# Fill without an advance at a run's end, w_in loads behind their casts, and a later query load, in a hybrid decoder layer on eight cores

### What is the reference?

```python
h = modulate(x, sh1, sc1)                   # adaLN: mod = silu(c) @ w_ada + b_ada
q, k, v_a, z = jnp.split(h @ w_in[l], [D_ATTN, 2 * D_ATTN, 3 * D_ATTN], axis=-1)
# causal differential attention, 4 heads with two softmax maps of width 64 each:
#   a = (softmax(q1 k1^T) - lam * softmax(q2 k2^T)) v, then rms_norm
a = rms_norm(diff_attention(q, k, v_a, lam), subln_g[l]) * (1.0 - lam_init)
u, vs = jnp.split(jax.nn.gelu(z), 2, axis=-1)
g_out = spatial_gating(u, vs, ...)          # u * (W_s layer_norm(vs) + b)
mixed = jnp.concatenate([a, g_out], axis=-1) @ w_out[l]
x = layer_norm(DEEPNORM_ALPHA * x + (1.0 + g1) * mixed, ln1_g[l], ln1_b[l])
h = modulate(x, sh2, sc2)
f = (jax.nn.silu(h @ w_gate[l]) * (h @ w_up[l])) @ w_down[l]
x = layer_norm(DEEPNORM_ALPHA * x + (1.0 + g2) * f, ln2_g[l], ln2_b[l])
```

### What was edited?

Three edits. In `weave`, a unit that ends a run no longer lets 8 more of the fill's cost be given right behind it; the fill follows its even share alone. Only w_in halves 4 and 5 are still loaded with the small constants; each of the halves 6 to 9 is loaded at the step "wc" of the cast that frees its staging buffer. The load of a slot's queries back from HBM ("ql") moves from behind the store of the queries ("qst") to behind that slot's four gelu groups "zu" (for the slots where this comes after the second bound).

```diff
@@ weave @@
         out += unit
         due = total * (k + 1) / len(units)
-        if unit[-1][0] == "ep1":
-            due += 8
         while at < len(fill) and (given + cost(fill[at]) <= due or cost(fill[at]) == 0 or k == len(units) - 1):
@@ work_order @@
     for j in range(1, NSLOT):
-        order.insert(max(order.index(("qst", j)), order.index(("u", FIRST[j - 1] + 2))) + 1, ("ql", j))
+        order.insert(max(order.index(("zu", j, 3)), order.index(("u", FIRST[j - 1] + 2))) + 1, ("ql", j))
@@ sp_program @@
                     if tau == 0 and kc == 7:
                         small_loads()
-                        for s in range(4, 10):
+                        for s in range(4, 6):
                             wi_load(s)
                         for q in range(16, 20):
                             chunk_load(q)
+                elif kind == "wc":
+                    if step[1] + 2 < 10:
+                        wi_load(step[1] + 2)
                 elif kind == "kst":
```

### Where does the old version spend its time?

How to read it: one execution, slowest core, us unless ns; L and a number is a source line. 1 busy time by engine, 2 the same in 40 slices (tenths; PEclk the granted TensorE clock), 3 DMA queues, 4 the chain that set the end, 5 groups by cost and what they waited for, 6 DMA issues and landing times.

```text
span 2626.4 us, 56448 instructions; the slowest of 8 cores (2616.5 to 2626.4 us)
## 1 busy us (share of the span) xinstructions
PE 2393.1 (91%) x20428; PEld 1346.6 (51%) x20428; DVE 1302.1 (50%) x2634; ACT 1287.7 (49%) x1453; POOL 527.3 (20%) x392
## 2 busy tenths in 40 slices
PE   3678899999998899999999999999999999999896
PEld 1234455555555555555555555555555555555442
DVE  5165775674576445345445434454443344343564
ACT  1224455565565555555555555555555555554010
POOL 0021230221222130014005100500320050023054
PEclk9889999999999999999999999999999999999998
DMA  8866878879547545455553745555474455445342
GB/s 263 226 170 156 190 186 200 225 180 234 157 134 235 194 148 172 135 168 190 171 176 124 228 153 179 174 183 163 155 216 158 150 170 193 161 154 193 119 156 87
DMA packets 179781, 461.48 MB, mean 176 GB/s; under 512 B 17462, under 2 KB 54966, under 8 KB 159804
## 3 DMA queue, kind: packets, MB, share of 16 engines
q1 hardware_dynamic: 102908, 303.18, 36.1%
q10 hardware_dynamic: 73728, 135.30, 17.3%
q0 software_dynamic: 2880, 19.40, 5.0%
HBM read 431.07 MB, written 65.54 MB: 189 GB/s over the span
## 4 chain that ended last, share of the span: by engine, by line
PE 77%; DVE 9%; issue 5%; DMA 3%; ACT 3%; POOL 1%; ACTq 1%; SPq 1%; DVEq 0%; POOLq 0%
PE pst L880 22%; PE pst L759 17%; PE pst L891 11%; PE pst L740 10%; PE pst L861 4%; PE pst L811 3%; PE pst L818 2%; PE pst L839 2%; PE pst L825 2%; ACT PT L937 2%; PE pst L832 1%; PE pst L868 1%; DMA R<-w_ada 1%; DMA R<-w_in 1%; PE pst L731 1%
## 5 line engine op out<-in xcount | busy, mean ns | idle before, releaser
L937 ACT ACTIVATE PT<-pst 128x1024 bf16<-128x1024 f32 x1088 | 1050.2, 1022 | 690.2 <-PE pst L740 688.9
L880 PE MATMUL pst<-R 128*128 128x512 bf16 x2816 | 651.3, 380 | 27.3 <-DVE R L1215 15.1
L759 PE MATMUL pst<-Vr,PT 128*128 128x129 bf16 x8448 | 583.4, 222 | 6.1 <-DVE Ocp L1135 4.5
L759 PEld LDWEIGHTS pst<-Vr,PT 128*128 128x128 bf16 x8448 | 488.4, 98 | 122.8 <-issue 122.4
L880 PEld LDWEIGHTS pst<-R 128*128 128x128 bf16 x2816 | 264.5, 98 | 311.3 <-issue 40.2
L740 PE MATMUL pst<-QT,Kr 64*128 64x256 bf16 x4352 | 343.9, 274 | 26.3 <-ACT PT L937 25.0
L891 PE MATMUL pst<-R 128*128 128x512 bf16 x1408 | 326.4, 381 | 7.4 <-DMA R<-wd_b 4.9
L740 PEld LDWEIGHTS pst<-QT,Kr 64*128 64x128 bf16 x4352 | 167.7, 94 | 241.9 <-issue 222.2
L1215 DVE SCALAR_TENSOR_TENSOR R<-R,pst 128x512 f32<-128x512 f32 x176 | 120.8, 686 | 323.7 <-ACT R L998 323.6
L998 ACT ACTIVATE R<-pst 128x512 f32<-128x512 f32 x176 | 105.1, 597 | 239.6 <-PE pst L880 233.9
L1223 DVE SCALAR_TENSOR_TENSOR R<-R,pst 128x512 bf16<-128x512 f32 x176 | 121.0, 688 | 199.2 <-PE pst L880 197.4
(11 more groups left out here) (110 smaller groups left out, 2038.5 us busy)
## 6 DMA issues: line engine op xcount, KB each, us to landing
Vr<-Vs ACTq DMA_DIRECT2D x256, 260.0 KB, 4.9
Kr<-KTs ACTq DMA_DIRECT2D x256, 256.0 KB, 4.3
R<-wg_b SPq DMA_DIRECT2D x40, 1024.0 KB, 7.1
R<-wu_b SPq DMA_DIRECT2D x40, 1024.0 KB, 7.8
R<-xT SPq DMA_DIRECT2D x128, 256.0 KB, 10.3
R<-wd_b SPq DMA_DIRECT2D x32, 1024.0 KB, 8.2
R<-w_ada SPq DMA_DIRECT2D x48, 512.0 KB, 7.7
R<-wo_b SPq DMA_DIRECT2D x16, 1024.0 KB, 8.0
```

Of the source, the lines that this page charges most:

```text
L759: ins = e.matmul(out=Oacc(m, tb), lhsT=PT[n % 2][:, pair, m, t, tb * 128:(tb + 1) * 128], rhs=Vr[r][:, (starts[pair] + t) % 8, 0:129], sta ...
L880: ins = e.matmul(out=bk, lhsT=tile_of(wk, j, fg)[:, kc, fl * 128:(fl + 1) * 128], rhs=hT2[:, kc, :], start=(kc == 0), stop=(kc == 7))
L937: e.activation(out=dst, in_=src, func=AF.Exp, scale=0.125).then_inc(p_rdy, 1)
```

### What were the times without the change?

| | before |
|---|---|
| time, median of 3 (lowest, highest) | 2633.76 us (2632.44, 2743.88) |
| profiled execution: its time | 2627.93 us |
| profiled execution: span of the slowest core | 2626.4 us |
| PE busy | 2393.1 us, 91% |
| DVE, ACT busy | 1302.1 us, 50%; 1287.7 us, 49% |
| share of PE in the chain that ended last | 77% |
| PE busy in 80 to 120 us | 17.1 of 40 us |
| PE busy in 700 to 2300 us | 1537.0 of 1600 us |

### What happened to the run time?

Change in run time: +1.3%.

The kernel after took 2665.13 us (median of 5, 2662.54 to 2665.82) against 2632.44 us: ratio 1.0132, 95% interval 1.012 to 1.0144. It is 1.3% slower.

A forecast was written before the change was run, and what follows sets the result against it. The prediction took the kernel as bound by TensorE, with PE busy 91% of the span. From 2633.8 us it took 5 us for the start and 4 us for run ends: about 2625 us, 8 times in 10 between 2608 and 2641.

The forecast's parts named there:

- 5 us won in the start: Start: w_in loads at their casts let x loads go out some 25 us earlier; 12 us removed, 5 to 8 given back.
- 4 us at the run ends: Run ends, where the extra fill only moves: 7 us of exponential waits taken back, 3 us of new waits allowed.
- the sign of the forecast: Whole kernel: faster, 2633.8 to about 2625 us; within 2% 0.96, faster or slower by over 2% 0.02 each.
- the sum itself: Whole kernel: 2633.8 - 5 (start) - 4 (run ends), query load at 0, = about 2625 us.
- The worry named as the strongest way to a slower time: 64 run ends each cost PE some 0.3 us behind in-order VectorE, 19 us; start gives back its win: 2646 us.
- the 12.0 us wait: Start: PE waits 12.0 us for a copy out of PSUM behind the late x steps; this should vanish.
- 3 us of new waits: Run ends: accumulator copies, 0.76 us, should stay mostly covered by remaining fill and scores; 3 us of new waits allowed.
- 7 us of old ones: Run ends: units behind them no longer starved of fill; 7 of PE's 22.8 us waiting for exponentials taken back.
- The query load: Queries loaded later: SyncE is freed of one wait for a store, nothing waits for the load soon: 0.

### Why was the prediction wrong?

**The forecast** was 2625 us, 2608 to 2641, from 5 us won in the start and 4 us at the run ends. Measured: 2665.13 us against 2632.44 us.

**The main cause of the 33 us.** Two neighbouring cores (in some executions four) ran at a granted clock of 0.81 twice, for some 162 us each (1188 to 1350 and 1450 to 1612 us in the profile), and ended at 2661.0 and 2658.4 us, while the six others ended at 2603 to 2615 us, sooner than any core of the kernel before (2616 to 2626 us). By the weight loads in them, one for each matmul, 1120 against 1335 and 1202 against 1425 on a core of the same die at 2.4 GHz, they cost some 26 and 25 us. The metric is the slowest core, so a gain of some 13 us on six cores was turned into a loss of 33 us.

**Which edit.** With the fill edit alone, undisturbed executions took 2614 to 2622 us and five of ten had late pairs at 2638 to 2683 us. With the w_in and query edits alone the time was 2631.06 us, ratio 1.0003 (0.9992 to 1.0014), and none of eight had one. The kernel before had late pairs in 5 of 39, the kernel after in 5 of 5 at first, then, on two chips, in 1 of 6 and in 5 of 7. That all five executions of the first comparison had a late pair was in part chance. The undisturbed executions of the kernel after took 2615 to 2623 us, 10 to 15 us less than the kernel before beside them: on that side the sign of the forecast was right.

**The step that failed** was the sum itself: it priced waits and took it that the matmuls between them cost after the change what they cost before. The view of spans and clocks showed 0.979 to 0.984 on every core before, and the argument put at nothing, without a reason, that a pair of cores would be granted less; that term came to some 51 us on the slowest core.

**The worry named as the strongest way to a slower time** (run ends held up because VectorE is in order and behind) points to something real, in another size. VectorE's epilogue operations, 0.42 us alone, take 2.2 to 2.6 us beside GpSimd's operations of 1024 columns; with GpSimd's work cut to 8 columns the two that form the difference of the two maps (`t2b` and `dd` from `Ocp`) took at most 0.43 us, and none more than 1.4 us. Of the Trainium skill, "SBUF — State Buffer", "Who interferes with whom", states that a VectorE instruction with two SBUF inputs contends with a GpSimd instruction that reads SBUF; by that rule, the trace agrees. The long waits of PE aren't for the copied accumulators, though, but for a fill's copy out of PSUM behind three such operations: 4.27 and 4.78 us, where the kernel before waited 2.02 and 2.94 us.

**What sets off a stretch: not settled.** For: the two stretches of the kernel after and of the fill edit alone begin within some 10 us of such waits of 4.3 and 4.8 us, once PE's clock is back at 2.4 GHz, and in the kernel before with two inserted stalls of 15.7 and 6.2 us a pair went to 0.81 right behind the second (two of four executions had a late pair). Against: the same waits pass without a stretch on most cores, the stall of 15.7 us brought none on any core in the trace, and with GpSimd's work cut and eight inserted stalls of 2.6 to 8.9 us none of the eight brought one in the traced execution (two of ten had late pairs, as in two of thirteen of the kernel before beside it, and five of seven of the kernel after). That an even and dense flow is enough by itself is unlikely: the kernel with GpSimd's work cut had PE busy in 584.30 of 600 us, against 574.37 us, and no late pair in four executions, and the kernel before was as dense (575.56 us). A rival stays untested: GpSimd's wide work may matter by itself and not through the stalls, since the kernels without it had late pairs in 2 of 21 executions whatever their stalls, and those with it and the fill edit in 16 of 28. Shown is that the fill edit makes the stretches more frequent (late pairs in 16 of 28 executions with it and GpSimd's full work, in 5 of 47 without it, the runs with inserted stalls aside); that its longer stalls are how is only argued. Moving GpSimd's work away from the epilogues at full size, with the fill edit kept, wasn't tried.

**The start, forecast at 5 us won, gave nothing.** The forecast took 12 us of PE's waits away and gave 5 to 8 back, and both came so on the core that it was read from: the x loads went out sooner and the 12.0 us wait went, while the four w_in loads went out behind 2 MB of x and as much w_ada, the cast of one of them waited 14.39 us, a K copy behind it on ScalarE held PE for 14.23 us, and all waits for such copies grew from 12.1 to 19.6 us. What failed was to read the start from that one core, core 4. On the seven others the K copies had held PE for 3.0 to 5.9 us only, and came to 17.4 to 21.3 us, so 12 to 17 us were given back there against 6 to 13 us removed. From slot 0's first matmul to the first transposes the median core took 71.9 us before and 76.9 us with the w_in and query edits (core 4: 80.9 and 79.1 us), to the first score matmuls 106.8 and 107.6 us.

**Run ends: 3 us of new waits were allowed, 7 us of old ones taken back.** Waits for the copied accumulators went from 4.5 to 7.1 us, which is the 3 us. Waits of the score matmuls for the exponentials fell from 25.0 to 6.2 us in the whole kernel, 19 us and not 7. Here are the waits of PE in 300 to 2350 us on an undisturbed core of the kernel after (in total, times, longest):

```profile
PE pst L881 <- DVE R L1224: 14.7, 6, 4.8
PE pst L881 <- DVE R L1216: 10.3, 6, 2.8
PE pst L741 <- ACT PT L938: 3.8, 8, 1.3
```

In the kernel before these three were 4.7, 12.9 and 22.8 us. Units behind a run's end are no longer short of fill, and some 7 us of the 19 come back in the first two of these rows, behind VectorE. Most of the rest comes back in others: all waits in the view sum to 94.4 us before and 91.7 us on this core now. The undisturbed gain of the fill edit, 2629.2 - 2616.8 = 12 us, was forecast at 4; these rows don't account for it.

**The query load**, forecast at nothing, was measured only with the w_in edit: together they give 0.

### What carries over to other kernels?

Where the metric is the slowest of eight cores, look at the spans and granted clocks of all cores before any wait: six cores were 13 us sooner here while the number got 33 us worse. Take several executions, and more than one chip, for the same kernel had late pairs in five of five at one time and in one of six on chip 15. When a fill is made more even, ask what stands in the in-order engine behind it: waits above 4 us appeared where VectorE's short operations met GpSimd's long ones, and making those meet less is worth a try, since the kernel was 2% faster with that work of GpSimd left out. Look at more than the slowest core also in a stage that all cores pass: the waits of core 4 in the start weren't those of the seven others.

### What did the runs show of the hardware?

- A granted clock of 0.81 on two neighbouring cores (0 and 1, 2 and 3, and so on) while the two others of the die stay at 1.00: 1120 weight loads in 148 us instead of 1335. The five traced in mid-kernel were held for 161 to 163 us, as long on both cores, and then given back under the same load; one from the start of dense matmuls held until 349 us, between falls to 1.2 GHz. Of the Trainium skill, "TensorE: Matmul & The Clock Gate", Part 1, "Seeing it yourself", has a peak-current limiter that takes a whole die to 13/16 of the clock once a third core of it runs dense matmuls, and holds it while the load lasts. The level agrees; in these traces the extent (a pair) and the end (after 162 us, PE still busy) do not.
- VectorE's two-input operations of 256 columns took 2.2 to 2.6 us beside GpSimd's 1024-column operations of 2.3 to 2.5 us, and 0.42 us without: each ends about when GpSimd's ends.
- In 60 to 80 us of the kernel before, with the small constant loads of the start on the queue, the DMA engines were 97% busy at 132 GB/s (in the 20 us ahead 98% at 314 GB/s); the w_in half issued behind these loads at 70.20 us landed 17.3 us later, and its cast began at 87.60 us.
